# Loading the four weight quadrants of the first feed-forward parts in one go, a third weight split placed between hidden tiles, and an earlier first weight sum, in a two-block transformer kernel

**Profile.** How to read it: one execution, slowest core, us unless ns; L and a number is a source line. 1 busy time by engine, 2 the same in 40 slices (tenths; PEclk the granted TensorE clock), 3 DMA queues, 4 the chain that set the end, 5 groups by cost and what they waited for, 6 DMA issues and landing times.

```text
span 2901.9 us, 38609 instructions
## 1 busy us (share of the span) xinstructions
PE 2866.1 (99%) x16106; PEld 2366.1 (82%) x16106; DVE 1694.3 (58%) x2470; ACT 1227.0 (42%) x1882; POOL 74.1 (3%) x63
## 2 busy tenths in 40 slices
PE   7999999999999999999999999999999999999999
PEld 6778887888887777888888877888888877887887
DVE  6776665655255656533335764666674663656677
ACT  5555422235233333532224455454444455444444
POOL 0000011110000000000000000000000000000000
PEclk9999999999999999999999999999999999999999
DMA  8443355542432222233332222234423222234323
GB/s 307 163 137 117 117 187 183 185 139 88 101 99 66 78 69 76 69 106 95 101 102 84 85 87 73 88 102 131 131 80 103 77 84 73 88 117 131 103 88 115
DMA packets 224637, 320.93 MB, mean 111 GB/s; under 512 B 16496, under 2 KB 123344, under 8 KB 223568
## 3 DMA queue, kind: packets, MB, share of 16 engines
q1 hardware_dynamic: 207504, 266.96, 28.7%
q0 software_dynamic: 11888, 49.29, 5.4%
q10 hardware_dynamic: 5072, 2.23, 0.3%
HBM read 308.98 MB, written 2.11 MB: 107 GB/s over the span
## 4 chain that ended last, share of the span: by engine, by line
PE 91%; DVE 4%; ACT 2%; DMA 1%; issue 1%; ACTq 0%; SPq 0%; DVEq 0%
PE G L2403 47%; PE G L2410 16%; PE G L2462 5%; PE G L2356 4%; PE G L2445 4%; PE X L2356 4%; PE X L2729 1%; DMA raw<-in_hgrn_w_in 1%; PE G L2428 1%; PE X L2507 1%; PE X L2743 1%; DVE w_lo L1440 1%; PE X L2829 1%; PE X L2839 1%; PE G L2785 1%
## 5 line engine op out<-in xcount | busy, mean ns | idle before, releaser
L2403 PE MATMUL G<-u_hi,w_hi 128*128 128x512 f32 x2096 | 835.4, 399 | 1.9 <-issue 1.9
L2403 PE MATMUL G<-u_hi,w_lo 128*128 128x512 f32 x2096 | 818.1, 390 | 0.0
L2403 PE MATMUL G<-u_lo,w_hi 128*128 128x512 f32 x2096 | 817.7, 390 | 0.0
L1440 DVE TENSOR_TENSOR w_lo<-raw,w_hi 128x2048 fp32r<-128x2048 f32 (+3 forms) x210 | 472.0, 2249 | 439.6 <-ACT w_hi L747 438.6
L747 ACT CAST w_hi<-raw 128x2048 fp32r<-128x2048 f32 (+3 forms) x214 | 401.8, 1878 | 424.2 <-DMA raw<-in_w_ff 145.5
L2403 PEld LDWEIGHTS G<-u_hi,w_hi 128*128 128x128 f32 x2096 | 393.9, 188 | 89.2 <-issue 9.3
L2403 PEld LDWEIGHTS G<-u_hi,w_lo 128*128 128x128 f32 x2096 | 393.9, 188 | 84.8
L2403 PEld LDWEIGHTS G<-u_lo,w_hi 128*128 128x128 f32 x2096 | 394.4, 188 | 78.4 <-issue 1.4
L2243 DVE TENSOR_TENSOR hid_f<-silu_g,G 128x512 f32<-128x512 f32 x44 | 30.1, 687 | 169.9 <-PE G L2403 156.7
L1564 DVE SCALAR_TENSOR_TENSOR acc<-ada_raw,cond,acc 128x512 f32<-128x512 f32 x140 | 105.2, 751 | 13.8 <-DMA ada_raw<-in_ada_w 3.9
L2445 PE MATMUL G<-u_hi,w_hi 128*128 128x256 f32 x384 | 109.2, 284 | 2.8 <-DVE u_lo L1710 2.8
(11 more groups left out here) (512 smaller groups left out, 4723.7 us busy)
## 6 DMA issues: line engine op xcount, KB each, us to landing
raw<-in_ffn_w_in SPq DMA_DIRECT2D x88, 512.0 KB, 4.8
ada_raw<-in_ada_w POOLq DMA_DIRECT2D x40, 1024.0 KB, 5.7
raw<-in_w_ff SPq DMA_DIRECT2D x72, 512.0 KB, 4.4
raw<-in_w_in SPq DMA_DIRECT2D x56, 512.0 KB, 4.2
raw<-in_attn_w_in SPq DMA_DIRECT2D x96, 256.0 KB, 3.7
raw<-in_ffn_w_out SPq DMA_DIRECT2D x40, 512.0 KB, 4.7
raw<-in_hgrn_w_in SPq DMA_DIRECT2D x32, 512.0 KB, 4.9
yT<-in_w_ff SPq DMA_DIRECT2D x28, 512.0 KB, 7.6
```

Source lines behind the costliest of these rows:

```text
L1440: tt(w_lo[slot][:, 0:nk, 0:w], raw[slot][:, 0:nk, 0:w], w_hi[slot][:, 0:nk, 0:w].bitcast(F32), ALU.subtract).then_inc(s_lo, 1)
L2403: ins = mm(G[0:c1_ - c0, m, :], w[iw][:, k, c0:c1_], xs[ix][:, x0(b) + kk, :], start=first, stop=last, skip_group_check=True)
```

**Timings so far.**

| | before |
|---|---|
| median of 3 runs | 2903.53 us (2900.95 to 2904.97) |
| profiled execution, its own time | 2903.78 us |
| its span | 2901.9 us |
| PE (TensorE matmul) busy | 2866.1 us (99%) |
| DVE (VectorE) busy | 1694.3 us (58%) |
| ACT (ScalarE) busy | 1227.0 us (42%) |
| DMA | 320.93 MB, mean 111 GB/s |

**Reference program.**

```python
D_MODEL = 1024; SEQ = 512; DEPTH = 2; D_FF_2 = 4 * D_MODEL

def hybrid_layer(x, ...):
    ...
    x = x + mixed @ w_out

    u = jax.nn.relu(rmsnorm(x, norm_ffn) @ w_ff1)
    return x + (u * u) @ w_ff2
```

**Modification.** Three things move; no arithmetic is added or left out.

- In the first part of each layer all four quadrants are asked for together, ahead of the weight chunk (1, 0) of `ff_in` in SyncE's order, once `s_u` shows that all 15 or 21 times 8 operand tiles are made. Before, two quadrants were asked for ahead of chunk (1, 1), when the GEMM before had summed its tiles, and the other two behind it, when the first block of `ff_in` was done.
- The first split of `ff_st`'s loop (the weights of the third product) moves into `ff_in`'s second block: on ScalarE behind the third tile, on VectorE ahead of the fourth tile's sums.
- The first weight sum (W12 += W22) moves from the split of the second product's weights to the first block of `ff_in`, ahead of its third tile's sums, in all seven parts. It waits for all four quadrants there.

```diff
--- before.py
+++ after.py
@@ -277,6 +277,7 @@
         relu_part = [cosT, sinT]
         first_product = masks[:, 0:4 * S].bitcast(F32).rearrange("p (t n) -> p t n", t=2)
         W11, W21, W22, W12 = (t[:, i:i + 4, :] for t in (yT, tmp) for i in (0, 4))
+        U_MADE = {"ff_in00": 15 * KT, "ff_in10": 21 * KT}
         quadrants = ((W11, 0, 0), (W22, 1, 1), (W12, 0, 1), (W21, 1, 0))
         weights_of = {B11: W11, B12_22: W12, B_SUM3: W11, B21: W21, B11_12: W12, B_SUM4: W21, B22: W22}
         hg_state = yT[:, 0:4, :].rearrange("p a (b c) -> p (a b) c", c=P)
@@ -674,17 +675,13 @@
                         c = g["c0"] + b * g["chunks"] + s
                         if c < SLOTS:
                             continue
-                        if name in ("ff_in00", "ff_in10") and (b, s) == (1, 1):
-
-                            sp.wait_ge(s_tile, g["t0"])
-                            quadrant_loads(name, range(2))
+                        if name in ("ff_in00", "ff_in10") and (b, s) == (1, 0):
+
+                            sp.wait_ge(s_u, U_MADE[name])
+                            quadrant_loads(name, range(4))
                         wait_used(sp, c - SLOTS)
                         chunk(name, s, b)
-                if name in ("ff_in00", "ff_in10"):
-
-                    sp.wait_ge(s_tile, g["t0"] + 4)
-                    quadrant_loads(name, range(2, 4))
-                elif name.startswith("ff_in") and name != f"ff_in0{FF_PARTS - 1}":
+                if name.startswith("ff_in") and name not in U_MADE and name != f"ff_in0{FF_PARTS - 1}":
 
                     sp.wait_ge(s_lo, plan[f"ff_st{name[-2]}{int(name[-1]) - 1}"]["c0"] + len(PRODUCTS))
                     quadrant_loads(name, range(4))
@@ -811,6 +808,8 @@
                         if m and not in_two:
                             act.wait_ge(s_ff, squared + t)
                             upper(b, m - 1)
+                        if (b, m) == (1, 2):
+                            split("ff_st" + name[-2:], 0, 0)
                     if in_two:
                         split(name, b, 1)
                         for m in range(3):
@@ -1391,7 +1390,7 @@
                             n.give(sc.copy(mx_hi[:, k, :], gate[:, k, :]), s_uhi)
                     linear(name, mixed_hi, bs=range(2, 4))
                 elif name.startswith("ff_st"):
-                    for s in range(len(PRODUCTS)):
+                    for s in range(1, len(PRODUCTS)):
                         split(name, 0, s)
                 elif name.startswith("ff_in") and name != f"ff_in0{FF_PARTS - 1}":
                     hidden_part(name)
@@ -1439,12 +1438,15 @@
                 nk, w = extent(c)
                 tt(w_lo[slot][:, 0:nk, 0:w], raw[slot][:, 0:nk, 0:w], w_hi[slot][:, 0:nk, 0:w].bitcast(F32), ALU.subtract).then_inc(s_lo, 1)
 
+            def first_sum(q):
+
+                for j in range(2):
+                    dve.wait_ge(s_quad[j], 64 * (q + 1))
+                tt(W12, W12, W22, ALU.add).then_inc(s_wsum, 1)
+
             def weights_lower(c, q, i):
 
                 if i == B12_22:
-                    for j in range(2):
-                        dve.wait_ge(s_quad[j], 64 * (q + 1))
-                    tt(W12, W12, W22, ALU.add).then_inc(s_wsum, 1)
                     dve.wait_ge(s_wsum, 3 * q + 1)
                     dve.wait_ge(s_lo, c)
                     tt(W11, W11, W12, ALU.add).then_inc(s_wsum, 1)
@@ -1462,7 +1464,8 @@
                 into = (None, (2, second, ALU.subtract), (2, first, ALU.add), (0, first, ALU.add), (2, second, ALU.subtract), (2, first, ALU.add),
                         (0, second, ALU.subtract))
                 for s in range(len(PRODUCTS)):
-                    split(name, 0, s)
+                    if s:
+                        split(name, 0, s)
                     for t in range(2):
                         dve.wait_ge(s_prod, 14 * q + 2 * s + t + 1)
                         if 14 * q + 2 * s + t >= 4:
@@ -1504,10 +1507,14 @@
                         split(name, b, 1)
                     for m in range(4):
                         t = 4 * b + m
+                        if b == 0 and m == 2:
+                            first_sum(q)
                         if in_two and m == 2:
                             split(name, b, 1)
                         if m > 1:
                             lower(b, m - 2)
+                        if (b, m) == (1, 3):
+                            split("ff_st" + name[-2:], 0, 0)
                         dve.wait_ge(s_ff, squared_before(q) + t + 1)
                         dve.wait_ge(s_fr, split_before(q) + t - 1)
                         a11, a21 = first_hidden[:, m, 0:256], first_hidden[:, m, 256:512]
```

**Forecast.** TensorE was taken to bound the kernel. Per layer 5.3 us more, 3.0 less, 0.4 left over make +2.7, +5.4 for both; with 0.6 for the five other parts, 2903.5 + 6.0 = 2909.5 us, range 2904.0 to 2915.5.

**Effect.** Slower: a run takes 0.80% more time than it did.

The changed kernel takes 2928.1 us (2926.0 to 2929.7), beside 2904.25 us for the kernel before on the same chips. The ratio is 1.0080, with a 95% interval of 1.0068 to 1.0092: 0.8% slower, some 24 us. The profiled execution took 2928.27 us, with a span of 2926.4 us.

What follows compares the result with a forecast made beforehand.

Steps and rivals of the forecast that it cites:

- a term mis-sized: First part of each layer: chunk (1, 0), queued behind four quadrants, makes TensorE wait about 5.3 us before the second block.
- the sum took for granted: First part of each layer: 5.3 us more, 3.0 less, 0.4 left over, so +2.7 us, +5.4 us for both.
- the step that failed: Five other parts: VectorE waits for quadrants, hidden splits still in time with about half a microsecond to spare; 0.6 us added.
- The gain: First part of each layer: TensorE's 3.0 us wait for the third product's lower weights, 6.1 us in all, nearly all removed.
- what is left over: First part of each layer: 0.4 us stays for the last hidden split, which now stands behind the third product's weights.

**Why the prediction was wrong.**

The prediction was 2909.5 us; measured were 2928.1 us. The direction was right, and so was one of the two places of the loss, the first part of each layer. The other, the five other parts, was put at 0.6 us and holds about half of the loss.

- **Main cause 1: the weight chunk queued behind the quadrants.** In each layer's first part the weights of the second hidden block are now asked for behind 4 MB of quadrants, which in turn wait until the operand is complete. TensorE stood 8.0 and 7.5 us in front of that block. With this order alone put back, the kernel took 2909.3 us, 18.8 us less, and both waits were gone. The prediction named this mechanism and its chain (landing, cast of 1.9 us, subtraction of 2.3 us), but gave it 5.3 us a layer: **a term mis-sized**. It read the landing, 15.6 us after the first request, from where the traffic of a like load, one chunk and four quadrants in the second part, fades out in a 2 us wide slice. The landing came 18.1 us after it, and TensorE was ready for the block 14.4 us after the request (1906.8 to 1921.2), so that landing, cast and subtraction left 8.0 us. Of the 2.5 us that were missing, 1.2 are the reading: the trace of the kernel before has the last transfer of that load issued at about 2004.3 and landed 11.6 us later, at 2015.9, which is 16.8 us after the first request at 1999.1. The other 1.3 us are that this load ran longer than the one in the second part.
- **The clock was left out.** In the 8 us of idle time the granted clock fell to 0.5, which is 1.2 GHz, and the matmuls behind it started 0.43 us apart, not 0.23: the first 7 in one layer, the first 11 in the other. The 96 matmuls of the block took 23.5 and 24.6 us in the two layers, not 21.8 us: 4.6 us that stand in no wait. In the kernel before, a 3.0 us wait had left the clock at 1.00, which is what the sum took for granted. The Trainium skill (page "TensorE: Matmul & The Clock Gate", section "Part 1: The HAM clock gate", under "Wait — 56ns, not 53.3ns?") has 512-column matmuls start 426.7 ns apart at the low level; the trace agrees, with 0.43 us from 1929.76 to 1930.19.
- **Main cause 2: the early weight sum in the five other parts.** The prediction gave it 0.6 us in all; it costs 13.9 us. With the sum alone back in its old place in these five parts the kernel took 2914.2 us, and all eleven short waits inside the products, 11.1 us together, were gone; the rest of the 13.9 fits the restarts (24 matmuls behind such a wait take 5.71 us, not 5.44, which is 3.0 us for eleven). This is **the step that failed**. It was seen that VectorE would stand in front of the sum until the quadrants land; in the trace that is 7.5 us in the second part. But the backlog was followed only to the third product's hidden sums, where some half a microsecond seemed to be left, and not through the products. Even there it came too late in four places, by 0.5 us at most. The subtraction for the fifth product had ended only 2.0 us ahead of its matmul in the kernel before, 0.7 of which pass between the two in any case. In the second part it was delayed by 3.5 us, of which the stop in the third product hid 0.6, and TensorE waited 1.6 us; each of the five parts has such a wait of 1.5 to 1.6 us. Whether the early sum alone, without the moved third split, would cost as much was not run.
- **The gain was about right, what is left over was not.** Both waits of 3.0 us for the third product's weights went. The prediction left 0.4 us a layer for the last hidden split. With the moved third split alone, 3.8 us of 6.1 us of waits were left, 0.4 us a layer at that split and 1.5 to 1.6 us in front of the fifth product, and the kernel took 2898.3 us, ratio 0.9986. With both causes undone and the rest of the change kept, 0.9 us a layer was left, in front of the fifth product, and it took 2895.85 us, 0.9973 of the time before (0.9964 to 0.9983).
- **What adds up.** The falls with the chunk alone and with the sum alone put back, 18.8 and 13.9 us, make 32.7; with both put back the kernel fell by 32.3. The rest of the change wins 7.2 us against 2903.07 us of the kernel before in the same comparison, so 32.3 less 7.2, or 25.1 us, is the whole loss by these runs; the changed kernel's own comparison, with 2904.25 us for the kernel before, gave 23.9 us.
- **What stays open.** That the chunk landed late because the next chunk shared the DMA engines was tested by holding that chunk back, and fell: the landing came 18.0 us after the operand again. The rate shows a tail of about two microseconds at a sixteenth of the full rate, and the packets in it start one at a time; why one DMA engine would be behind was not tried. A packet of 16 KB in another queue, which takes about 1.0 us, falls into that load and not into the one the forecast was read from; that it is the cause isn't shown. The profiled execution after also reached the changed stretch 3.7 us earlier than the one before (1906.8, not 1910.5 us). Nothing of the change acts there, and five further kernels, also unchanged up to there, reached it at 1906.0 to 1908.3 us; what sets it stays open.

**What to carry to other kernels.**

Ahead of moving loads forward in a shared queue, list what then stands behind them, with the time when each is first used: here one weight chunk in the wrong place in each of two layers cost 18.8 us, where the waits to be won were 6.1 us. An operation moved to an earlier place of an in-order engine brings its waits along; follow its backlog to the last consumer with the least slack, not to the next one. And price a wait of TensorE by the granted clock behind it as well: waits of 3.0 us cost 0.3 us more each (5.76 us, not 5.44, for the 24 matmuls behind), waits of 7.5 to 8.0 us about 2.3 us more.

**What was not expected of the hardware.**

- A wait of 8.0 us brought the granted clock down and cost 1.8 us behind it, one of 7.5 us in the other layer 2.8 us; the shorter one cost more. In the kernel with the weight sum put back, two waits of 7.5 us each cost 2.2 and 3.2 us, so in these traces the length of the wait alone doesn't tell the price.
- A queued load of 5.2 MB ended with about two microseconds at 56 and then 26 GB/s behind 380 to 400 GB/s, and the consumer waited for that tail. Loads of the same size took 15.2 to 17.2 us from first to last packet in the traces of this case.
